# Engine orders from passes by latest times, the sample tile in two column tiles, five weight units given back later

**Profile.** One profiled execution on the slowest core, in us unless ns is written; L12 is line 12 of the kernel. 1 busy time (PEld: TensorE's weight loads), 2 busy tenths in 40 slices (PEclk: granted clock), 3 DMA queues, 4 the chain that ended last, 5 costly groups with the idle time before them and its releaser, 6 DMA issues.

```text
span 2798.1 us, 44609 instructions; the slowest of 8 cores (2783.6 to 2798.1 us)
## 1 busy us (share of the span) xinstructions
PE 2697.7 (96%) x13992; PEld 1363.3 (49%) x13992; DVE 1912.2 (68%) x2171; ACT 1421.5 (51%) x2572; POOL 1065.5 (38%) x1256
## 2 busy tenths in 40 slices
PE   5999999999999999999999899999999999999998
PEld 3555545455454554545544344434444444444443
DVE  4887548876388774787756687458864887468863
ACT  5754436644366443574445554346543655346543
POOL 4344306444054430544413444044431554144430
PEclk9999999999999999999999999999999999999999
DMA  9374337563164731739338385184834485274821
GB/s 187 65 133 82 56 64 95 106 106 67 31 118 87 131 66 30 117 61 160 68 90 167 67 150 88 35 125 84 135 67 73 92 141 101 38 128 86 137 57 50
DMA packets 194198, 261.53 MB, mean 93 GB/s; under 512 B 137520, under 2 KB 138928, under 8 KB 193968
## 3 DMA queue, kind: packets, MB, share of 16 engines
q0 software_dynamic: 52992, 189.82, 40.5%
q1 hardware_dynamic: 140976, 68.85, 12.1%
HBM read 406.88 MB, written 9.29 MB: 149 GB/s over the span
## 4 chain that ended last, share of the span: by engine, by line
PE 87%; DVE 3%; issue 3%; DMA 3%; ACT 2%; POOL 1%; DVEq 0%; SPq 0%; ACTq 0%; POOLq 0%
PE psum_all L529 87%; DMA sb_h<-sb_hs 2%; ACT sb_r L553 1%; DVE sb_tp L579 1%; DVE sb_r L579 1%; DMA sb_x<-xp 1%; POOL sb_ss L567 1%; DVE sb_hs L579 1%; DVE sb_x L567 1%; POOL sb_r L567 1%; DMA sb_w<-wts 0%; ACT sb_ss L553 0%; DVE sb_r L567 0%; DVEq L310 0%; DVE sb_r L913 0%
## 5 line engine op out<-in xcount | busy, mean ns | idle before, releaser
L529 PE MATMUL psum_all<-sb_h,sb_w 128*128 128x386 bf16 (+5 forms) x9600 | 1778.1, 346 | 52.8 <-DMA sb_h<-sb_hs 18.8
L529 PEld LDWEIGHTS psum_all<-sb_h,sb_w 128*128 128x128 bf16 x9600 | 939.2, 98 | 867.6 <-issue 85.9
L579 DVE SCALAR_TENSOR_TENSOR sb_r<-psum_all,sb_vec,sb_r 128x976 f32<-128x976 f32 (+6 forms) x1016 | 1004.1, 1017 | 286.7 <-ACT sb_r L553 183.5
L567 POOL TENSOR_TENSOR sb_r<-sb_r 128x1152 bf16<-128x1152 f32 (+18 forms) x416 | 646.9, 1556 | 735.5 <-DVE sb_r L579 293.6
L529 PE MATMUL psum_all<-sb_w,sb_r 128*128 128x512 bf16 (+1 forms) x4080 | 904.5, 379 | 8.1 <-DVE sb_r L579 4.1
L553 ACT ACTIVATE sb_r<-psum_all,sb_vec 128x976 f32<-128x976 f32 (+8 forms) x548 | 479.6, 882 | 593.9 <-PE psum_all L529 374.5
L529 PEld LDWEIGHTS psum_all<-sb_w,sb_r 128*128 128x128 bf16 (+1 forms) x4080 | 394.3, 98 | 501.8 <-issue 51.3
L579 DVE SCALAR_TENSOR_TENSOR sb_tp<-psum_all,sb_ss,sb_g 128x1024 f32<-128x1024 f32 (+1 forms) x136 | 174.0, 1280 | 313.0 <-ACT sb_ss L553 312.7
L553 ACT ACTIVATE sb_r<-psum_all 128x1024 bf16<-128x1024 f32 (+4 forms) x296 | 220.7, 748 | 323.8 <-PE psum_all L529 321.3
L553 ACT ACTIVATE sb_r<-sb_r 128x384 f32<-128x384 f32 (+6 forms) x376 | 288.0, 767 | 72.3 <-DVE sb_r L579 63.4
L579 DVE SCALAR_TENSOR_TENSOR sb_hs<-sb_x,sb_ss,sb_g 128x1024 bf16<-128x1024 f32 (+1 forms) x128 | 188.2, 1470 | 120.0 <-ACT sb_ss L553 84.6
(11 more groups left out here) (45 smaller groups left out, 555.7 us busy)
## 6 DMA issues: line engine op xcount, KB each, us to landing
sb_w<-wts POOLq DMA_DIRECT2D x360, 512.0 KB, 8.1
sb_g<-gains SPq DMA_DIRECT2D x33, 512.0 KB, 7.9
sb_x<-xp SPq DMA_DIRECT2D x16, 512.0 KB, 8.8
yp<-sb_x SPq DMA_DIRECT2D x16, 512.0 KB, 2.6
sb_h<-sb_hs SPq DMA_TRANSPOSE x127, 3.1
sb_pm<-pm POOLq DMA_DIRECT2D x8, 128.0 KB, 12.3
sb_tp<-gains SPq DMA_DIRECT2D x1, 512.0 KB, 16.2
sb_uo<-stf SPq DMA_DIRECT2D x1, 352.0 KB, 12.3
```

The costliest lines, as they stand in the source:

```text
L529: P.op(PE, lambda h: h.matmul(oa, la, ra, start=start, stop=stop), kind="mix" if mixing[0] else None, reads=[lv.r(llo, lhi), rv.r(rlo, rhi ...
L567: fn = lambda h: h.tensor_tensor(oa, aa, ba, op)
L579: P.op(DVE, lambda h: h.scalar_tensor_tensor(oa, aa, sc, ba, op0, op1), reads=reads, writes=list(ors), cost=t_dve(n, n <= 512 and not ars[ ...
```

**Timings so far.**

| | before |
|---|---|
| time, median of 3 runs | 2800.05 us (lowest 2799.63) |
| profiled execution, its own time | 2799.65 us |
| span of the slowest core in the profile | 2798.1 us (cores 2783.6 to 2798.1) |
| TensorE (PE) busy | 2697.7 us, 96% of the span, 13992 matmuls |
| weight loads (PEld) | 1363.3 us, 49% |
| VectorE (DVE) / ScalarE (ACT) / GpSimd (POOL) | 1912.2 (68%) / 1421.5 (51%) / 1065.5 us (38%) |
| chain that ended last, by engine | PE 87%, DVE 3%, issue 3%, DMA 3%, ACT 2%, POOL 1% |
| weight loads by DMA | 360 of 512 KB, 8.1 us from issue to landing |

**Reference program.**

```python
D_MODEL, SEQ, DEC_SEQ, DEPTH, D_FF = 1024, 2048, 64, 4, 2816
for l in range(DEPTH):                       # for the prompt (zero history) and the sample (carried state)
    h = rmsnorm(x, g_pre_mix)
    z = h @ w_in                             # [v_pool | B | C | u], 512 columns each
    ya = (multiscale_pool(v_pool) per group @ pool_mix) * pool_scale   # windows 2, 4, 8, 16
    yb = B * causal_dwconv(C * u, width 3)
    mix = concat(head_rmsnorm(ya), head_rmsnorm(yb)) @ w_out
    x = x + rmsnorm(mix, g_post_mix)
    h = rmsnorm(x, g_pre_ffn)
    g, v = split(causal_dwconv(h @ w_up, width 3))     # 2 x 2816 columns
    x = x + rmsnorm((silu(g) * v) @ w_down, g_post_ffn)
y = rmsnorm(x, g_final)                      # the states of pool and both convolutions are outputs too
```

**Modification.**

- `schedule` runs the simulated layout (`order`) six times. Each run also gives, walking backward, the latest time at which every item could run without moving the end; these times, averaged over the runs, rank the items of the next run. The order with the earliest simulated end is kept.
- The 64-row sample tile: the two 512-column halves of its out and down products go to the two halves of the partitions of one PSUM bank (`half`, `part`), as two column tiles of the array. Its x, norms, residual add and gains lie as 128 x 512 instead of 64 x 1024 (`rstd_split`, `gain_split`, gains loaded a second time in that layout), and it takes two transposes.
- In block 1 the last two tiles of down take turns of four steps instead of one (`RUN`), and six up units instead of four go chunk by chunk (`nlead`).
- Five of the eleven down units are given back only behind the last transposes of the layer (`HELD`).

```diff
@@ -27,6 +27,9 @@
 NLEAD = 3
 NLAST = 2
 DEFER = False
+RUN = (1, 4)
+HELD = 5
+PASSES = 6
 POPS = ({0: 1, 1: 1}, {0: 2, 1: 2, 2: 2})
 EARLY = (0, 2)
...
     def schedule(self):
+        best, prio = None, None
+        alts = [(o, o.eng, o.fn, o.cost, o.alt) for o in self.ops if o.alt]
+        for k in range(PASSES):
+            for (o, eng, fn, cost, alt) in alts:
+                o.eng, o.fn, o.cost, o.alt = eng, fn, cost, alt
+            end, late = self.order(prio)
+            kept = [(o.eng, o.fn, o.cost, None) for (o, _, _, _, _) in alts]
+            if best is None or end < best[0]:
+                best = (end, self.streams, kept)
+            prio = {q: (v + prio[q]) / 2 for q, v in late.items()} if prio else late
+        self.streams = best[1]
+        for (a, b) in zip(alts, best[2]):
+            a[0].eng, a[0].fn, a[0].cost, a[0].alt = b
+
+    def order(self, prio):
...
+        if prio is not None:
+            for it in items:
+                it.prio = prio[it.idx]
+        ranked = sorted(items, key=lambda it: it.prio)
+        queue = {e: [it for it in ranked if it.eng == e or (it.ops[0].alt and it.ops[0].alt[0] == e)]
...
-                    link = max(s + 0.8, link) + 1.5
+                    link = max(s + 0.8, link) + (1.5 if it.cost < 0.5 else it.cost)
...
+            span[it.idx] = (done - begun + lat, free[e] - begun)
         self.streams = streams
+        end = max(free.values())
+        late, after = {}, end
+        for it in reversed(chain):
+            (whole, hold) = span[it.idx]
+            t = min((late[x.idx] for x in it.succ), default=end) - whole
+            late[it.idx] = min(t, after - hold) if it.eng == PE else t
+            if it.eng == PE:
+                after = late[it.idx]
+        return end, late
...
+    def part(self, s):
+        return V(self.b, self.off, self.n, self.dt, 64, 64 * s)
...
-        def mm(out, lhsT, rhs, start, stop):
+        def mm(out, lhsT, rhs, start, stop, half=None):
             (ov, olo, ohi), (lv, llo, lhi), (rv, rlo, rhi) = out, lhsT, rhs
             oa, la, ra = ov.rows(lhi - llo).ap(olo, ohi), lv.ap(llo, lhi), rv.ap(rlo, rhi)
+            cost = max(0.07, ((ohi - olo) / 2.4 + 2.5) / 1000)
+            if half is not None:
+                oa = ov.part(half).ap(olo, ohi)
+                cost = (0.02, cost)[half]
             P.op(PE, lambda h: h.matmul(oa, la, ra, start=start, stop=stop), kind="mix" if mixing[0] else None,
-                 reads=[lv.r(llo, lhi), rv.r(rlo, rhi)], writes=[ov.r(olo, ohi)],
-                 cost=max(0.07, ((ohi - olo) / 2.4 + 2.5) / 1000))
+                 reads=[lv.r(llo, lhi), rv.r(rlo, rhi)], writes=[ov.r(olo, ohi)], cost=cost)
...
+        def rstd_split(src, used, eng):
+
+            a1, r1, v1 = ss_col(128)
+            sv = src
+            if isinstance(used, V):
+                oj, rj, sj = used.ap(0, 512), [used.r(0, 512)], sv.ap(0, 512)
+            else:
+                (vs, lo) = used
+                w0, st = vs[0].off, vs[1].off - vs[0].off
+                oj = vs[0].b.t[:, w0:w0 + 8 * st].bitcast(BF16).rearrange("p (k c) -> p k c", k=8)[:, :, lo:lo + 64]
+                rj = [v.r(lo, lo + 64) for v in vs[:8]]
+                sj = sv.ap(0, 512).rearrange("p (k c) -> p k c", k=8)
+            act_op(oj, rj, sj, [sv.r(0, 512)], AF.Square, 512, sv.b.psum, scale=1.0 / 32, accum=(a1, r1))
+            a3, r3, v3_ = ss_col(128)
+            for s in range(2):
+                vcopy(DVE, (v3_.part(s), 0, 1), (v1.part(1 - s), 0, 1))
+            a2, r2, v2 = ss_col(128)
+            stt((v2, 0, 1), (v1, 0, 1), (epsv.ap(0, 1), epsv.r(0, 1)), (v3_, 0, 1), ALU.add, ALU.add)
+            if eng == POOL:
+                tt(POOL, (v2, 0, 1), (v2, 0, 1), (halfv, 0, 1), ALU.pow)
+            else:
+                act((v2, 0, 1), (v2, 0, 1), AF.Ln, kind="root")
+                act((v2, 0, 1), (v2, 0, 1), AF.Exp, scale=-0.5, kind="root")
+            return v2
...
+            if p < 128:
+                x, hb = xv[t["x"]], hst[k]
+                gain_split(hb, x, rstd_split(x, used, eng), gslot)
+                a = H0 + t["a"]
+                for s in range(2):
+                    dst, src, ks = h3[:, 4 * s:4 * s + 4, a:a + p], hb.part(s).ap(0, 512), range(4 * s, 4 * s + 4)
+                    turned.append(P.op(SP, lambda h, o_=dst, i_=src: h.dma_start_transpose(out=o_, in_=i_),
+                                       reads=[hb.r(0, 512)], writes=[hv[kt].r(a, a + p) for kt in ks],
+                                       dma=True, kind="t", cost=0.8))
+                del turned[:-2]
+                return
...
+            if p < 128:
+                f, tv, x = banks[2 * pk], tmp[k], xv[t["x"]]
+                gain_split(tv, f, rstd_split(f, used, ACT), "post")
+                tt(POOL, (x, 0, 512), (x, 0, 512), (tv, 0, 512), ALU.add, alt=DVE)
+                return
...
-                    for si, kts in enumerate(steps):
+                    run = RUN[bi] if len(ts_) > 1 else 1
+                    for s0 in range(0, len(steps), run):
                         for t, pk in zip(ts_, pks):
                             a, p = t["a"], t["p"]
-                            P.begin()
-                            for ki, kt in enumerate(kts):
-                                ws = units[kt // 2][0]
-                                for hf in range(2):
-                                    c0_ = (kt % 2) * D + hf * 512
-                                    mm((banks[2 * pk + hf], 0, 512), (lhs[kt], a, a + p), (ws, c0_, c0_ + 512),
-                                       si == 0 and ki == 0, si == len(steps) - 1 and ki == len(kts) - 1)
-                            P.end()
+                            for si in range(s0, min(s0 + run, len(steps))):
+                                P.begin()
+                                for ki, kt in enumerate(steps[si]):
+                                    ws = units[kt // 2][0]
+                                    for hf in range(2):
+                                        c0_ = (kt % 2) * D + hf * 512
+                                        mm((banks[2 * pk + (hf if p == 128 else 0)], 0, 512), (lhs[kt], a, a + p),
+                                           (ws, c0_, c0_ + 512), si == 0 and ki == 0,
+                                           si == len(steps) - 1 and ki == len(steps[si]) - 1, hf if p < 128 else None)
+                                P.end()
                         if relq:
-                            release(units[si][1])
+                            for si in range(s0, min(s0 + run, len(steps) - HELD)):
+                                release(units[si][1])
...
-                nlead = NLEAD + bi
+                nlead = NLEAD + 3 * bi
...
+                for (_, q) in du[-HELD:]:
+                    release(q)
```

More of the change, by code:

```diff
@@ L166, in schedule @@
                 items[k].succ.append(it)
-        queue = {e: [it for it in items if it.eng == e or (it.ops[0].alt and it.ops[0].alt[0] == e)]
+        if prio is not None:
[3 more added lines that the diff above has]
+        queue = {e: [it for it in ranked if it.eng == e or (it.ops[0].alt and it.ops[0].alt[0] == e)]
                  for e in ENGINES}
@@ L172, in schedule @@
         streams = {e: [] for e in ENGINES}
+        chain, span = [], {}
         recent = []
@@ L215, in schedule @@
             streams[e] += it.ops
+            chain.append(it)
+            begun = s
             left -= 1
@@ L327, with __init__ @@
 class V:
-    def __init__(self, b, off, n, dt, p=128):
+    def __init__(self, b, off, n, dt, p=128, p0=0):
         self.b = b
+        self.p0 = p0
         self.off = off
@@ L337, in __init__ @@
             assert off + n <= b.width, (b.name, off, n, b.width)
-            self.base = b.t[0:p, off:off + n]
+            self.base = b.t[p0:p0 + p, off:off + n]
         else:
             assert n % 2 == 0 and off + n // 2 <= b.width, (b.name, off, n, b.width)
-            self.base = b.t[0:p, off:off + n // 2].bitcast(BF16)
+            self.base = b.t[p0:p0 + p, off:off + n // 2].bitcast(BF16)
     def ap(self, lo, hi):
@@ L468, in build_nc @@
         gv = {"post": V(b_g, 0, D, F32), "pre": V(b_g, D, D, F32), "tmp": V(b_tp, D, D, F32)}
+        gs = {"post": V(b_x, 8 * D, 512, F32), "pre": V(b_x, 8 * D + 512, 512, F32)}
         vec = V(b_vec, 0, NV, F32)
@@ L642, in build_nc, with load_gain @@
         P.op(DVE, lambda h: h.memset(hz, 0.0), writes=[hv[kt].r(H0 - 2, H0) for kt in range(KT)])
-        def load_gain(slot, row, kind="d"):
+        def load_gain(slot, row, kind="d", split=False):
+            if split:
+                g = gs[slot]
+                for s in range(2):
+                    dma(SP, g.part(s).ap(0, 512), gain_d[row:row + 1, 512 * s:512 * s + 512].broadcast_to([64, 512]),
+                        writes=[g.r(0, 512)], cost=0.5, kind=kind, after=turned)
             g = gv[slot]
@@ L713, in rstd_tok, with gain_split @@
             return (a2, r2)
```

(30 more changed lines are left out.)

**Predicted.** The prediction took TensorE to bound the kernel (2697.7 of 2798.1 us busy). Its terms summed as 2800 - 25 - 13 - 8 - 6 - 2 = 2746, with 4 given back: 2750 us, range 2722 to 2785.

**Effect.** Change in run time: -1.2%.

The changed kernel takes 2767.98 us (median of 4 runs, three of them at 2766.9 to 2768.4) against 2800.35 us: ratio 0.9882, 95% interval 0.9865 to 0.9900, or 32 us less. In some runs the cores of one die show a lower clock and take longer: such runs are left out of every comparison, and of their traces only the cores of the other die are read.

A forecast was written before the change was run, and what follows sets the result against it.

The forecast's parts named there:

- The column halves run side by side: -25 us.: Sample tile's 240 matmuls: two column tiles hide one of each pair, about -28 us, counted -25 for 240 weight loads.
- The rival that the halves run one after the other: Sample tile: column halves run in series with their loads in the open; part of the 2850 us case, no separate chance.
- That saving is all on the path, and can be added to the others.: Sample tile: the about -28 us is all on the path; its -25 is summed with the other terms.
- The layer end with 11.6 us of idle: -9, and -4 for the clock.: Block 1, 1800 to 1980: holding five units back frees transposes, -9 us, and -4 of 5 us lost to clock 0.97.
- The change of blocks: -8 us.: 1500 to 1650, 13.3 us idle at clock 0.94: better orders and the held units should give -8 us.
- The other layer ends: -6 us.: Six other layer ends, idle near 5 us each: two more lead units and latest-time orders give -6 in all.
- The tail: -2 us.: Tail, 12.9 us idle: a serial chain over the sample tile whose steps halve in part, -2 us.
- The other side: Halves in series, three other block 1 ends stall (11.6 us, 5 of clock each): 2850 us; slower by over 2%: 0.05.

**Why the prediction came out as it did.**

The kernel went from 2800 to 2768 us, 32 us less, where 2750 was forecast, with a range of 2722 to 2785. The direction and the bound (TensorE, 96% busy) were right. The main cause is the sample tile in two column tiles: the busy time of its 240 matmuls fell from 60.8 to 30.3 us, and TensorE's idle time stayed at 100 us in sum, because layer ends gave some 15 us (half of it at the one end that was delayed on that core alone) and a longer stall at the change of blocks took 14 us back. Neither part of the change gives this alone: with the column tiles alone the kernel took 2829 us, with the new orders alone and the sample tile as before 2785 us. The forecast was 18 us too low: the change of blocks came out 22 us worse than its term, and it was luck that the column halves, 5 us better than theirs, covered a part of that.

- *The column halves run side by side: -25 us.* Right, and small by 5: the trace shows -30.5 us, and the weight loads, for which 3 us had been held back, left 0.2 us of idle before these matmuls. The Trainium skill, TensorEngine Tiling (Array Packing), section Theoretical Speedup, gives up to a factor of 2 for a dimension of 64 or less; the trace agrees, with 60.8 to 30.3 us. The rival that the halves run one after the other is refuted.
- *That saving is all on the path, and can be added to the others.* It came in full with the whole change, but the parts do not add. With the column tiles alone, on the old orders, the kernel took 2829 us: TensorE comes to the layer ends of block 1 earlier, the sample's norm and its two transposes do not, and the three inner ends idle 10.7 to 17.5 us each on all cores, where 4.7 to 6.0 stood on all cores but one before. The clock falls with it, from 0.990 to 0.984 over the span of the slowest core. The new orders alone gave 15 to 20 us, and the column tiles on top of them 13 to 17 more. Saved work on a busy engine counts only if there is other work to put in its place; the ranking by latest times (six passes of the layout) and the rules for held units, turns and lead units do that: with the column tiles and the six passes the kernel took 2789 us, with the column tiles and the other rules 2791.5, with all of them 2768.
- *The layer end with 11.6 us of idle: -9, and -4 for the clock.* The stretch fell to 3.8 us at a clock of 0.99, as forecast. But the row was from one core: the seven others idled 4.7 to 5.6 us there in the same execution. It was a delay of that core, not a feature of every layer end.
- *The change of blocks: -8 us.* This is the step that failed. Idle there rose from 13.3 to 27.0 us and the clock fell from 0.94 to 0.90. The forecast took it that held units free the transposes there too. In the code they do not: the norms and transposes of the last tiles are put off into the next block's projection, and the units are given back ahead of them, so that weight loads, stores of y, loads of x and transposes meet in 40 us. Holding the units until those transposes are through took the kernel to 2756.8 us; transposes then landed in 3.8 us instead of 11.9, so the weight loads are what the stall hangs on. The two half loads of the sample's x, the second of which waits for the first, are one place where it showed: issued back to back they saved about 4 us, and on the slowest core VectorE stood for a transpose instead. The Trainium skill, DMA: Bandwidth & Descriptors, section Queues, rings and completion order, says that a DMA engine takes turns between its queues packet by packet; the landing times fit that, as loads on one queue stretch transposes on another, though no run here shows single packets. Why the stall is longer than before the change stays open: before, nine weight loads stood in 60 us there instead of seven, the transposes took 9.8 us, and TensorE idled 13.3. Holding the five units did not make it longer, since with every unit given back at once the stretch idles 19.9 to 27.4 us on six of the cores (the two others come there some 30 us later), about as with the change.
- *The other layer ends: -6 us.* They gave some 8 (in block 0 the ends fell from 6.8, 5.3 and 5.4 to 3.4, 3.6 and 3.3 us).
- *The tail: -2 us.* Nothing: 12.9 us of idle before, 13.4 after. Its steps are shorter, but the exchange of the two halves' sums adds others.

The other side had the halves in series, and a stall like that of the one core at the three other layer ends of block 1. The halves ran side by side, and the three inner ends idle 3.7 to 6.1 us on all cores. It was not the held units alone that kept them short: with every unit given back at once they idle 4.6 to 7.3 us, and the kernel takes 2778 us, a likely 10 us more. With the ranking left out they idle 8.7 to 15.9 us, with the ranking but without the held units, the turns and the lead units 5.4 to 10.3 (on four cores), and with the column tiles alone 10.7 to 17.5: the stall that the other side feared is real, and the ranking together with the turns and the lead units kept it away.

**What to carry to other kernels.**

Time taken off a bottleneck engine is worth what the engine can do in that time: look at what it waits for next, and see that the chain beside it is not made longer by the same edit. A rule that keeps transfers out of the way of others has to be checked where the program moves those others, such as at a change of blocks. Before a saving is priced from one core's row, look whether the other cores show the same wait.

**What was not expected of the hardware.**

Two matmuls with a 64-column stationary, into the two halves of the partitions, cost the time of one: 240 in 30.3 us of busy time, 126 ns each at a length of 383 ns. A load of 128 KB took 23.1 us to land, in a stretch where one of 256 KB had taken 7.4 us before, because of what else was under way: with five weight loads held back until later, the two loads of 128 KB took 3.9 us in the median, against 15.0.
